# A down layer by Strassen's algorithm on pairs of token tiles, with the ninth tile at the end of every two steps

## The chip, the core and the metric

The kernel runs on one core of a Trainium2 chip. The metric is the device time of one execution in microseconds: 1561.91 us is the median of three runs (1558.73, 1561.91, 1562.32). Profiles are of one execution each. Engines are named as in the profile: PE is TensorE, DVE VectorE, ACT ScalarE, POOL GpSimd and SP the queue that issues most DMAs.

## The reference, cut to what matters

The kernel computes one layer of a streaming encoder: a pre-norm, one input projection, retention and sparse attention side by side, an output projection, and then the part that matters here:

```
mix = concat([o_ret, o_att]) @ w_out
h = x + rms_norm(mix, g_post_mix)
f = rms_norm(h, g_pre_ffn) @ w_up            # 1152 x 1024 @ 1024 x 4096
f = square(relu(f)) @ w_down                 # 1152 x 4096 @ 4096 x 1024, the down layer
y = h + rms_norm(f, g_post_ffn)
```

There are 1152 tokens: 1024 of a prompt (eight tiles of 128) and 128 of running streams (the ninth tile). All data are fp32.

## The kernel before, in words

Every fp32 matrix is split into a high part (a copy rounded by ScalarE to the fp32r format) and a low part (the difference, by VectorE or GpSimd), and each product is the sum of three matmuls: high by high, high by low, low by high (`three_products`, lines 387 to 391).

The up layer runs over 16 steps of 256 columns of `w_up` (`STEPS`, `FB`, `FC` = 2 blocks of 128). Within a step the eight prompt tiles are multiplied by Strassen's algorithm already: seven products of 12 matmuls into 128x512 banks, and 24 matmuls of 256 columns for the ninth tile (`odd_tile`). VectorE adds partial products and applies the squared ReLU (`squared`, L2538), ScalarE keeps copies (`kept`), and the result of the step, two blocks of 128 by 1152 tokens, is stored to a DRAM scratch `f_d` by ScalarE's queue (`store`, L2428). GpSimd makes the low halves of the `w_up` blocks and of their sums.

The down layer (`down_programs`, L2677) runs over the same 16 steps. In each, SP loads 256 rows of `w_down` into `raw_d` (L2710, 1 MB) and the step's rows `f_raw` (L2720); ScalarE rounds the weights (`weights_hi`, L2760, one operation of 128x2048) and the rows of three token tiles (`rows_hi`, L2769, 128x768); GpSimd makes the low weights (L2804) and VectorE the low rows (`rows_lo`, L2774). TensorE takes three groups of three tiles; one tile is two halves of 512 columns, two blocks and three products, 12 matmuls into a bank of 128x1024. There are four banks. VectorE adds each to the running sum `acc` of that tile (L2832; L2830 copies in step 0), and TensorE reuses a bank when its sum is taken. The order on each engine is fixed by hand; every wait is on a semaphore count.

After the last step each tile is finished: ScalarE squares and sums its rows (L2789), GpSimd forms the reciprocal root (L2808, L2811), VectorE multiplies by it and by the gain (L2838, or L2848 with L2854), the residual `h` is added (POOL L2816, DVE L2844), and SP stores the tile (L2751).

Of the kernel before, what the change touches and what calls it, by code (L numbers as in the profile page):

```python
# [134 lines left out]
def hybrid_layer_kernel(nc, a, o):  # L135
# [18 lines left out]
    f_d = nc.dram_tensor("f_scratch", [STEPS, P, FC, TOK], F32, kind="Internal").ap()  # L154
# [1858 lines left out]
FIRST = [0, 1, 6, 7]  # L2013
FIRST_PRODUCTS = 9
# [22 lines left out]
class Room:  # L2037
# [5 lines left out]
    def __init__(self, nc, stage, under):  # L2043
# [14 lines left out]
        self.wu = both("wu", 98304, [P, SLOTS, KH, P])  # L2058
        self.w_sum = at("w_sum", 139264, [P, 4, KH, P])

        hi, lo = 98304, 98304 + 20480
# [10 lines left out]
        self.wd = [[v[:, k * FB * DC:(k + 1) * FB * DC].rearrange("p (f n) -> p f n", f=FC) for k in range(2)] for v in flat]  # L2072
        self.f_out = [at(f"f_out{i}", 57344 + 9216 * i, [P, FC, TOK]) for i in range(2)]
        self.f_raw = [at("f_raw0", 57344 + 18432, [P, FC, TOK]), at("f_raw1", 57344, [P, FC, TOK])]
        self.dump = at("dump", 57344 + 27648, [P, D])
        self.acc = at("acc", 98304, [P, TILES, D])
        flat = [u[:].rearrange("p j c n -> p (j c n)") for u in self.xb]
        self.fT = [v[:, 0:2 * FC * GT].rearrange("p (b f n) -> p b f n", b=2, f=FC) for v in flat]
        flat = stage[:].rearrange("p b d -> p (b d)")
        self.kept = [flat[:, 512 * i:512 * (i + 1)] for i in range(3)]  # L2080
        self.fo = flat[:, 1536:1792]
# [317 lines left out]

def up_programs(nc, wide, paired, w_up, sem, ident, room, f_d):  # L2400
# [12 lines left out]
    keep_done, formed, squared_done = sem("ml_keep"), sem("ml_formed"), sem("ml_squared")  # L2413
# [8 lines left out]
    LOS = 4 * PT - PT + 2  # L2422

    def store(act, n):
        act.wait_ge(squared_done, 3 * (n + 1))
# [12 lines left out]
    def room_free(eng, n):  # L2438

        if n >= 2:  # L2440
            eng.wait_ge(f_stored[n % 2], 16 * (n // 2))
        else:
            eng.wait_ge(n_last, PT // 2)
            eng.wait_ge(c_lo, 2 if n == 0 else 3)

    def scalar(act):
# [11 lines left out]
        def corner(n, cells, src):  # L2458
            room_free(act, n)
            nc.scalar.activation(cells, src, ACT.Relu).then_inc(a_in, 1)  # L2460
            act.wait_ge(a_in, n + 1)
            nc.scalar.activation(cells, cells, ACT.Square).then_inc(f_act, 1)
# [8 lines left out]
        def first_step():  # L2471
# [12 lines left out]
            corner(0, f_out[0][:, 0, HT:SEQ], first[0])  # L2484
# [5 lines left out]
        def step(n):  # L2490
# [9 lines left out]
            nc.scalar.activation(kept[2], first[n % 2], ACT.Copy).then_inc(keep_done, 1)  # L2500
            if n == STEPS - 1:
                room.down_hi(act)
            if n + 1 < STEPS:
                for i in range(6):
                    split(n + 1, i)
            act.wait_ge(used, products_before(n) + 7)
            odd_rows(n)
            act.wait_ge(used, products_before(n) + 8)
            corner(n, f_out[n % 2][:, 1, 0:HT], first[n % 2])
# [13 lines left out]
        keep_odd(STEPS - 1)  # L2523

# [10 lines left out]
    def vector(dve):  # L2535
        def squared(cells, count):
            dve.wait_ge(formed, count)
            nc.vector.scalar_tensor_tensor(cells, cells, 0.0, cells, ALU.max, ALU.mult).then_inc(squared_done, 1)  # L2538

        def first_step():  # L2540
            out = f_out[0]
# [3 lines left out]
            for k, src in ((0, cross), (1, spare)):  # L2545
                dve.wait_ge(used, 2 * k + 2)
                dve.wait_ge(keep_done, k + 1)
                cells = out[:, k, 0:HT]
                nc.vector.tensor_tensor(cells, src, kept[k], ALU.add).then_inc(formed, 1)
                squared(cells, k + 1)  # L2550
            room.sums_lo(dve, 2)
            dve.wait_ge(used, 8)
            cells = out[:, 1, HT:SEQ]
            nc.vector.tensor_copy(cells, side).then_inc(formed, 1)
            squared(cells, 3)
            room.sums_lo(dve, 3)

        def step(n):
            out = f_out[n % 2]
# [3 lines left out]
            cells = out[:, 0, 0:HT]  # L2563
            nc.vector.tensor_tensor(cells, cross, kept[0], ALU.add).then_inc(formed, 1)  # L2564
            squared(cells, x11(n + 1))
# [4 lines left out]
            cells = out[:, 0, HT:SEQ]  # L2570
            nc.vector.tensor_tensor(cells, side, kept[2], ALU.add).then_inc(formed, 1)
            squared(cells, x12(n + 1))
            dve.wait_ge(used, products_before(n) + 6)
            dve.wait_ge(keep_done, keep5(n + 1))
            cells = out[:, 1, HT:SEQ]
            nc.vector.tensor_tensor(cells, first[n % 2], kept[1], ALU.add).then_inc(formed, 1)
            squared(cells, x22(n + 1))
# [8 lines left out]
        room.down_lo(dve)  # L2586
# [89 lines left out]

def down_programs(nc, wide, paired, a, rows, w_down, sem, room, half, f_d, hres, y_p, y_s):  # L2677


    Q = STEPS * GROUPS  # L2680
    OVER = products_before(STEPS - 1)
    raw_d, raw_f, fT, wd, acc = room.raw_u, room.f_raw, room.fT, room.wd, room.acc
    dn = [paired[0], wide[1], wide[0], paired[1]]
    raw_d = room.raw_u[:].rearrange("p c n -> p (c n)").rearrange("p (f n) -> p f n", f=FC)
    used, u_lo, u_sum, c_lo = sem("ml_product"), sem("ml_u_lo"), sem("ml_u_sum"), sem("ml_c_lo")
    formed, x21, fo_kept = sem("ml_formed"), sem("ml_x21"), sem("ml_fo_kept")
    f_stored = [sem("ml_f_stored0"), sem("ml_f_stored1")]
    d_in, d_hi, d_lo = sem("ml_d_in"), sem("ml_d_hi"), sem("ml_d_lo")
    f_in, f_hi, f_lo = [sem("ml_f_in0"), sem("ml_f_in1")], sem("ml_f_hi"), sem("ml_f_lo")
    dn_done, added = sem("ml_dn"), sem("ml_added")  # L2690
    h_out = [sem("ob_h_out0"), sem("ob_h_out1")]

    flat = room.raw_u[:].rearrange("p c n -> p (c n)")
    gain, junk = (flat[:, i * D:(i + 1) * D] for i in range(2))
    hb = [room.stage[:, 0], room.stage[:, 1], junk]
    squares, st = room.dump, room.fn_st
# [5 lines left out]
    ADDED = TILES * (STEPS - 1)  # L2702

    def weights_in(sp, n):
        if n == 0:
            sp.wait_ge(u_lo, splits_before(STEPS))
            sp.wait_ge(u_sum, 4 * (STEPS - 1))
        else:
            sp.wait_ge(d_lo, n)
        sp.dma_start(raw_d, down_rows(w_down, n * FB)).then_inc(d_in, 16)  # L2710

    def rows_in(sp, n):
        if n == 0:
            sp.wait_ge(c_lo, 4)
        elif n == 1:
            sp.wait_ge(f_stored[0], 16 * (STEPS // 2))
        else:
            sp.wait_ge(f_lo, GROUPS * (n - 1))
        sp.wait_ge(f_stored[n % 2], 16 * (n // 2 + 1))
        sp.dma_start(raw_f[n % 2][:], f_d[n]).then_inc(f_in[n % 2], 16)  # L2720

    def sync_first(sp):
        rows_in(sp, 0)
        weights_in(sp, 0)
        rows_in(sp, 1)

    def sync(sp):
        for n in range(1, STEPS):
            weights_in(sp, n)
            if n + 1 < STEPS:  # L2730
                rows_in(sp, n + 1)

        def finished(t):
            sp.wait_ge(*((y_done, t + 1) if t < 3 else (z_done, t - 2)))

        def residual_in(t):
            if t >= 3:
                finished(t - 3)
            sp.dma_start(hb[t % 3], hres[t * P:(t + 1) * P]).then_inc(h_in[t % 3], 16)
# [3 lines left out]
        sp.wait_ge(d_lo, STEPS)  # L2743
        sp.dma_start(gain, broadcast_row(a["g_post_ffn"])).then_inc(gain_in, 16)
        for t in range(3):
            residual_in(t)
        for t in range(TILES):
            finished(t)
            if t + 3 < TILES:
                residual_in(t + 3)  # L2750
            sp.dma_start(rows(y_p, y_s, t), acc[:, t]).then_inc(y_out, 16)  # L2751
        sp.wait_ge(y_out, 16 * TILES)

    def weights_hi(act, n):
        act.wait_ge(d_in, 16 * (n + 1))
        if n < 2:
            act.wait_ge(used, OVER + 3 + n)
        else:
            act.wait_ge(dn_done, TILES * (n - 1))
        nc.scalar.activation(wd[0][n % 2], raw_d, ACT.Copy).then_inc(d_hi, 1)  # L2760

    def rows_hi(act, q):
        n, g = divmod(q, GROUPS)
        act.wait_ge(f_in[n % 2], 16 * (n // 2 + 1))
        if q < 2:
            act.wait_ge(used, OVER + 1)
        else:
            act.wait_ge(dn_done, 3 * (q - 1))
        nc.scalar.activation(fT[0][:, q % 2], raw_f[n % 2][:, :, g * GT:(g + 1) * GT], ACT.Copy).then_inc(f_hi, 1)  # L2769

    def rows_lo(dve, q):
        n, g = divmod(q, GROUPS)
        dve.wait_ge(f_hi, q + 1)
        nc.vector.tensor_tensor(fT[1][:, q % 2], raw_f[n % 2][:, :, g * GT:(g + 1) * GT],  # L2774
# [156 lines left out]
```

## Time and profile before

| quantity | value |
|---|---|
| runs | 1558.73, 1561.91, 1562.32 us; median 1561.91 |
| profiled execution | 1557.19 us, its span 1555.3 us |
| mean granted TensorE clock | 0.987 |
| TensorE busy | 1495.5 us, 96% of the span, 7956 matmuls |
| VectorE, ScalarE, GpSimd busy | 857.7, 708.1, 575.2 us |
| down layer | from 1142.8 us to the end |

The profiled execution lies 1.9 us above its span, which runs from the first to the last instruction. A busy PE row adds up pipelined matmuls, so the distance between starts, not the length of a row, is the pace. The "idle before" of a row and the engine named behind it tell what the instruction waited for last.

### The profile page before, as it was taken

To read this page: it belongs to the slowest core of one execution; us is meant where nothing else is said; L and a number is where in the kernel's file an instruction comes from. 1 tells how busy PE (TensorE), PEld (TensorE's weight loads), DVE (VectorE), ACT (ScalarE), POOL (GpSimd) and SP (SyncE) were. 2 spreads that over 40 slices of the span, in tenths; PEclk is the share of its full clock that TensorE was granted. 3 is DMA by queue.
4 is the path that set the end of the run, shared out by engine and by line. 5 is a ranking of instruction groups with operands and counts; after the bars stand their busy time and mean duration, and the time that the engine had idled before them with its cause. 6 is when DMAs were issued, how large, how long until landed. Compare 5 with 4: busy or idle time off the path is not lost.

```text
span 1555.3 us, 22691 instructions
## 1 busy us (share of the span) xinstructions
PE 1495.5 (96%) x7956; PEld 1251.0 (80%) x7956; DVE 857.7 (55%) x1673; ACT 708.1 (46%) x1515; POOL 575.2 (37%) x509
## 2 busy tenths in 40 slices
PE   7998999999998999999999999999999999999994
PEld 6985787877777788978878888888888888888883
DVE  5278677777875555323574333342355555555557
ACT  5467577767676876624353333433322211121112
POOL 2311366656532541023455545554522122121215
PEclk9999999999998999999999999999999999999997
DMA  7310312121136542043312332233252231312216
GB/s 223 92 28 13 106 38 53 49 53 45 41 76 133 140 111 61 8 154 115 117 49 108 115 112 71 106 115 113 103 191 75 98 115 59 115 61 112 105 65 202
DMA packets 115304, 145.68 MB, mean 94 GB/s; under 512 B 46040, under 2 KB 93560, under 8 KB 110968
## 3 DMA queue, kind: packets, MB, share of 16 engines
q1 hardware_dynamic: 111120, 124.36, 25.7%
q10 hardware_dynamic: 4072, 19.88, 3.2%
q8 instruction: 64, 1.05, 0.3%
q14 instruction: 48, 0.39, 0.1%
HBM read 105.96 MB, written 38.25 MB: 93 GB/s over the span
## 4 chain that ended last, share of the span: by engine, by line
PE 63%; DVE 2%; ACT 2%; issue 2%; POOL 2%; SPq 1%; DMA 0%; POOLq 0%; ACTq 0%; DVEq 0%
PE wide L389 10%; PE wide L390 10%; PE wide L391 10%; PE paired L389 8%; PE paired L390 8%; PE paired L391 8%; PE paired L1984 4%; PE wide L1957 2%; PE paired L1968 2%; POOL acc L2816 0%; POOL ob_h L2322 0%; PE paired L2248 0%; DVE qT L1837 0%; SPq L1625 0%; DVE ob_mT_lo L2336 0%
## 5 line engine op out<-in xcount | busy, mean ns | idle before, releaser
L2804 POOL TENSOR_TENSOR aT_lo<-raw_u,aT_hi 128x2048 fp32r<-128x2048 f32 x16 | 73.8, 4613 | 294.7 <-ACT aT_hi L2760 294.7
L2769 ACT ACTIVATE xb_hi<-f_raw 128x768 fp32r<-128x768 f32 x48 | 40.7, 848 | 300.6 <-PE wide L391 153.7
L2145 POOL TENSOR_TENSOR wu_lo<-raw_u,wu_hi 128x512 fp32r<-128x512 f32 x64 | 86.5, 1371 | 164.5 <-ACT wu_hi L2140 164.5
L389 PE MATMUL paired<-w_hi,aT_hi 128*128 128x512 f32 x320 | 132.6, 414 | 1.4 <-PEq L424 1.4
L391 PE MATMUL paired<-w_hi,aT_lo 128*128 128x512 f32 x320 | 127.1, 397 | 0.0
L2832 DVE TENSOR_TENSOR acc<-wide,acc 128x1024 f32<-128x1024 f32 x68 | 83.3, 1224 | 79.0 <-PE wide L391 79.0
L390 PE MATMUL paired<-w_lo,aT_hi 128*128 128x512 f32 x320 | 126.6, 396 | 0.0
L2832 DVE TENSOR_TENSOR acc<-paired,acc 128x1024 f32<-128x1024 f32 x67 | 82.0, 1224 | 76.6 <-PE paired L391 76.6
L389 PE MATMUL wide<-aT_hi,xb_hi 128*128 128x512 f32 x288 | 112.2, 389 | 0.2 <-DVE acc L2832 0.2
L389 PE MATMUL paired<-aT_hi,xb_hi 128*128 128x512 f32 x288 | 112.1, 389 | 0.0
L391 PE MATMUL wide<-aT_hi,xb_lo 128*128 128x512 f32 x288 | 112.0, 389 | 0.0
L390 PE MATMUL paired<-aT_lo,xb_hi 128*128 128x512 f32 x288 | 112.0, 389 | 0.0
L390 PE MATMUL wide<-aT_lo,xb_hi 128*128 128x512 f32 x288 | 112.0, 389 | 0.0
L391 PE MATMUL paired<-aT_hi,xb_lo 128*128 128x512 f32 x288 | 112.0, 389 | 0.0
L1070 ACT ACTIVATE spare<-scores,sl_key 128x768 bf16<-128x768 f32 (+2 forms) x96 | 100.3, 1045 | 11.2 <-DVE sl_key L1176 3.8
L374 POOL TENSOR_TENSOR w_lo<-stage,w_hi 128x512 fp32r<-128x512 f32 (+1 forms) x50 | 64.4, 1304 | 100.1 <-ACT w_hi L369 100.1
L2145 POOL TENSOR_TENSOR wu_lo<-w_sum,wu_hi 128x512 fp32r<-128x512 f32 x60 | 90.1, 1532 | 0.0
L1199 DVE TENSOR_SCALAR_CACHE_REDUCE spare<-scores,sl_key 128x384 bf16<-128x384 f32 (+3 forms) x128 | 86.9, 679 | 4.6
L2564 DVE TENSOR_TENSOR f_out<-wide,stage 128x512 f32<-128x512 f32 x15 | 10.4, 691 | 126.6 <-PE wide L391 126.6
L389 PEld LDWEIGHTS paired<-w_hi,aT_hi 128*128 128x128 f32 x320 | 60.6, 189 | 18.2 <-issue 5.0
L1984 PE MATMUL paired<-vt,pT 128*128 128x64 f32 x576 | 72.9, 272 | 1.0 <-ACT pT L1741 0.6
L1984 PEld LDWEIGHTS paired<-vt,pT 128*128 128x128 f32 x576 | 70.0, 193 | 2.5 <-ACT pT L1741 1.2
(332 smaller groups left out, 4126.6 us busy)
## 6 DMA issues: line engine op xcount, KB each, us to landing
f_scratch<-f_out ACTq DMA_DIRECT2D x16, 1152.0 KB, 4.2
f_raw<-f_scratch SPq DMA_DIRECT2D x16, 1152.0 KB, 5.1
raw_u<-in_w_up SPq DMA_DIRECT2D x16, 1024.0 KB, 5.3
raw_u<-in_w_down SPq DMA_DIRECT2D x16, 1024.0 KB, 7.3
stage<-in_w_in SPq DMA_DIRECT2D x32, 256.0 KB, 3.3
stage<-mix_scratch SPq DMA_DIRECT2D x9, 512.0 KB, 4.1
h_scratch<-ob_h SPq DMA_DIRECT2D x9, 512.0 KB, 2.9
out<-acc SPq DMA_DIRECT2D x9, 512.0 KB, 5.0
```

What stands on the lines that cost most here:

```text
L374: self.nc.gpsimd.tensor_tensor(lo, raw, hi.bitcast(F32), ALU.subtract).then_inc(self.lo_done, 1)
L389: nc.tensor.matmul(out, lhs[0], rhs[0], start=first, stop=False, skip_group_check=onto)
L390: nc.tensor.matmul(out, lhs[0], rhs[1], start=False, stop=False, skip_group_check=onto)
L391: return nc.tensor.matmul(out, lhs[1], rhs[0], start=False, stop=last, skip_group_check=onto)
L1070: nc.scalar.activation(act_junk[:, 0:P * (t + 1)], score[t][:], ACT.Sign, scale=-1.0, bias=limit, accum_out=c_sum[:, n:n + 1]).then_inc(sl ...
L1199: nc.vector.tensor_scalar(dve_junk[:, 0:cells.shape[1]], cells, limit, None, ALU.is_ge, ALU.add, accum_out=c_sum[:, n:n + 1]).then_inc(sl_ ...
L1957: mm = nc.tensor.matmul(qk[u % 2][:, c0:c0 + w], qT[:, (t + 1) % 2, KV * m + g], kT[k][:, g, c0:c0 + w], start=(k == 0), stop=(k == 1))
L1984: mm = nc.tensor.matmul(po[:, h * HD:(h + 1) * HD], pT[:, n % 3, k * P:(k + 1) * P], vt[:, k0 + k, 64 * g:64 * g + 64], start=(k0 + k == 0 ...
L2145: self.nc.gpsimd.tensor_tensor(self.room.wu[1][:, s], self.source(i), self.room.wu[0][:, s].bitcast(F32), ALU.subtract).then_inc(self.lo_d ...
L2769: nc.scalar.activation(fT[0][:, q % 2], raw_f[n % 2][:, :, g * GT:(g + 1) * GT], ACT.Copy).then_inc(f_hi, 1)
L2804: nc.gpsimd.tensor_tensor(wd[1][n % 2], raw_d, wd[0][n % 2].bitcast(F32), ALU.subtract).then_inc(d_lo, 1)
L2832: nc.vector.tensor_tensor(acc[:, t], dn[d % 4][:], acc[:, t], ALU.add).then_inc(added, 1)
```

## The change

The down layer works on two old steps at a time (`d`, eight of them): 512 rows of `w_down`, as two blocks f = 0 and f = 1 of two chunks n each. Token tile k and tile k+4 are a pair. For a pair, the rows form a 2 by 2 matrix (tile by block f), the weights another (block f by left or right half), and Strassen's algorithm (Winograd's form) takes seven products instead of eight. Each product is six matmuls of 512 columns into one of four half-banks `a` to `d`; three half-banks are opened twice within a pair, and two sets of four alternate between pairs. The weight sums T1 to T4 are VectorE's (`weight_sum`); each of the seven weight blocks is rounded by ScalarE and completed by GpSimd on its own (128x1024). The row sums S1 to S4 are formed in the up layer by VectorE (`sums`, `last_sum`), and stored with the step: 3968 columns a step in place of 2304. The ninth tile comes at the end of each `d`, with 24 matmuls from B11, B21, B22 and T3, for which the up layer forms one more sum (`odd_sum`). VectorE adds 128x512 pieces to `acc` (seven for a pair, two for the ninth tile), one of them, shared by three quarters of the output, to `acc_u`; in the last `d` it is spread by three sums (`spread`). In the up layer ScalarE's `store(n - 1)` moves behind the third `kept` copy; in the last up step ScalarE and VectorE prepare the first weights and rows. The finishing order becomes tiles 0, 4, 1, 5, 2, 6, 3, 7, 8, and GpSimd adds seven of the nine residuals instead of three.

The core of the diff (index arithmetic, buffers and semaphore names left out):

```diff
     def vector(dve):       # up layer
         def step(n):
-            out = f_out[n % 2]
+            last_sum(n - 1)
...
-            squared(cells, x11(n + 1))
+            square("c11", cells, x11(n + 1))
+            odd_sum(n - 1)
             if n + 1 < STEPS:
                 add_weights(n + 1)
...
+            square("c12", a21, x12(n + 1))
+            if n == STEPS - 1:
+                room.down_lo(dve)
...
+            square("c22", cells, x22(n + 1))
+            if n == STEPS - 1:
+                room.down_sums(dve)
+            sums(n)
...
+LAST_STEP = STEPS // 2 - 1
+ODD_TILE = 4
+SPLIT_ORDER = ("B11", "B21", "T1", "T3", "T2", "T4", "B22")
+PRODUCTS = (("B11", A11C, "a"), ("T1", S1C, "b"), ("B21", A12C, "c"), ("T3", S3C, "d"), ("T2", S2C, "a"), ("B22", S4C, "b"),
+            ("T4", A22C, "d"))
...
     def sync(sp):
+        odd_rows_in(sp, 0)
+        for d in range(LAST_STEP + 1):
+            rows_in(sp, d, 2)
+            if d < LAST_STEP:
+                weights_in(sp, d + 1)
+            rows_in(sp, d, 3)
+            if d < LAST_STEP:
+                rows_in(sp, d + 1, 0)
+                rows_in(sp, d + 1, 1)
+                odd_rows_in(sp, d + 1)
...
     def scalar(act):
+        weights_hi(act, 0, "T4")
+        weights_hi(act, 0, "B22")
+        for u, (d, k) in enumerate(units):
+            if u + 1 < len(units):
+                rows_hi(act, u + 1)
+            if d < LAST_STEP:
+                for w in {1: ("B11", "B21"), 2: ("T1", "T3"), 3: ("T2", "T4"), ODD_TILE: ("B22",)}.get(k, ()):
+                    weights_hi(act, d + 1, w)
+            elif k != ODD_TILE:
+                sums(2 * k)
+                sums(2 * k + 1)
+        sums(TILES - 1)
...
     def vector(dve):       # down layer
+        weight_sum(dve, 0, "T4")
+        for u, (d, k) in enumerate(units):
+            if u + 1 < len(units):
+                rows_lo(dve, u + 1)
+            if d == LAST_STEP and 1 <= k < ODD_TILE:
+                normalize(2 * k - 2)
+                normalize(2 * k - 1)
+            if k != ODD_TILE:
+                add_pair(u, d, k)
+                if d == LAST_STEP:
+                    spread(u, k)
+            else:
+                add_odd(u, d, 0)
+                add_odd(u, d, 1)
+            if d < LAST_STEP:
+                for w in {1: ("T1", "T3"), 2: ("T2",), 3: ("T4",)}.get(k, ()):
+                    weight_sum(dve, d + 1, w)
+        normalize(6)
+        normalize(7)
         weigh(8)
+        residual(7)
         scaled_residual(8)
...
     def tensor(pe):
+            for w, j, name in PRODUCTS:
+                if k == 0:
+                    pe.wait_ge(d_lo, split_at(d, w))
+                if name in opened:
+                    pe.wait_ge(added, sums_before[u] + {"a": 1, "b": 2, "d": 4}[name])
+                else:
+                    bank_free(u, d, k, name)
+                chain(banks[k % 2][name], fT[k % 2], j, slot(d, w), name not in opened, True,
+                      name in opened).then_inc(dn_done, 1)
+                opened.add(name)
```

## Rows read from the trace of the kernel before

**Rows 1.** Page, part 2: busy tenths and granted clock in 40 slices.
```profile
PE   7998999999998999999999999999999999999994
...
PEclk9999999999998999999999999999999999999997
```

**Rows 2.** Windows, the down layer without its ends: busy us (x instructions), clock, DMA.
```profile
1155.00:1520.00 365.00, 365.00 (x1612) 302.24 (x1611) 202.40 (x179) 65.26 (x63) 66.06 (x18) 1.00 0.24 91
```

**Rows 3.** Timeline of PE: the down layer's first matmuls and its last (start, length).
```profile
1142.78 0.48 PE L389 MATMUL paired<-aT_hi,xb_hi 128*128 128x512 f32 x1
1143.09 0.40 PE L390 MATMUL paired<-aT_lo,xb_hi 128*128 128x512 f32 x1
...
1534.85 0.39 PE L391 MATMUL paired<-aT_hi,xb_lo 128*128 128x512 f32 x1
```

**Rows 4.** Timeline, one hand-over: the next tile's first matmul, then the eviction.
```profile
1501.91 0.39 PE L389 MATMUL paired<-aT_hi,xb_hi 128*128 128x512 f32 x1
...
1502.11 1.23 DVE L2832 TENSOR_TENSOR acc<-paired,acc 128x1024 f32<-128x1024 f32 x1 [1.50 <-PE paired L391]
```

**Rows 5.** Single lines of the kernel: min/median/max ns, first and last start.
```profile
L2774 DVE TENSOR_TENSOR xb_lo<-f_raw,xb_hi x48: 948/950/959, 1140.4 to 1521.6; 128x768 fp32r<-128x768 f32 x48
L2243 DVE TENSOR_TENSOR aT_lo<-x_sum,aT_hi x4: 2282/2830/3378, 786.8 to 812.9; 128x2048 fp32r<-128x2048 f32 x4
L2832 DVE TENSOR_TENSOR acc<-wide,acc x68: 1212/1225/1226, 1170.3 to 1541.5; 128x1024 f32<-128x1024 f32 x68
L1875 POOL TENSOR_TENSOR aT_lo<-stage,aT_hi x8: 2362/2378/2406, 520.0 to 581.2; 128x1024 fp32r<-128x1024 f32 x8
L2769 ACT ACTIVATE xb_hi<-f_raw x48: 832/849/850, 1133.8 to 1520.8; 128x768 fp32r<-128x768 f32 x48
L2789 ACT ACTIVATE dump<-acc x9: 1057/1061/1063, 1514.3 to 1546.2; 128x1024 f32<-128x1024 f32 x9
```

**Rows 6.** Timeline of POOL and DVE where both read SBUF at once.
```profile
799.00 3.42 POOL L2145 TENSOR_TENSOR wu_lo<-raw_u,wu_hi 128x512 fp32r<-128x512 f32 x2 [5.59 <-ACT wu_hi L2140]
801.19 1.78 DVE L2128 TENSOR_TENSOR w_sum<-raw_u 128x512 f32<-128x512 f32 x1
...
1133.95 4.61 POOL L2804 TENSOR_TENSOR aT_lo<-raw_u,aT_hi 128x2048 fp32r<-128x2048 f32 x1 [9.22 <-ACT aT_hi L2760]
1134.91 4.20 DVE L2538 SCALAR_TENSOR_TENSOR f_out<-f_out 128x512 f32<-128x512 f32 x1
```

**Rows 7.** Timeline of ACT and DVE in the last up step.
```profile
1131.47 0.60 ACT L2500 ACTIVATE stage<-paired 128x512 f32<-128x512 f32 x1 [1.85 <-PE paired L391]
...
1134.19 0.69 DVE L2571 TENSOR_TENSOR f_out<-paired,stage 128x512 f32<-128x512 f32 x1 [6.99 <-PE paired L391]
```

**Rows 8.** Windows: granted clock (the third number from the end) beside PE's busy time.
```profile
156.00:158.00 2.00, 2.00 (x9) 1.65 (x8) 0.50 (x1) 0.38 (x1) 0.34 (x2) 0.50 0.00 1
158.00:160.00 2.00, 2.00 (x9) 1.31 (x7) 1.01 (x3) 0.39 (x2) 0.64 (x4) 0.68 0.29 66
...
795.00:800.00 5.00, 5.00 (x27) 4.27 (x26) 3.72 (x4) 4.33 (x7) 1.00 (x1) 1.00 0.42 146
...
1538.00:1540.00 2.00, 0.00 (x0) 0.00 (x0) 2.00 (x3) 0.67 (x1) 0.76 (x2) 0.56 1.05 332
```

**Rows 9.** Timeline of PE: first matmul after each of two gaps.
```profile
155.46 0.56 PE L890 MATMUL ix_ps<-kiT_hi,iqS 128*128 128x272 f32 x1 [1.57 <-DVE kiT_lo L728]
...
794.78 1.09 PE L2248 MATMUL paired<-ident,ob_x 128*128 128x128 f32 x8 [2.28 <-DVE ob_x L2351]
```

**Rows 10.** Timeline of DVE at the end: neighbours, and its last instruction.
```profile
1544.93 1.22 DVE L2832 TENSOR_TENSOR acc<-paired,acc 128x1024 f32<-128x1024 f32 x1
1546.07 1.28 DVE L2854 SCALAR_TENSOR_TENSOR acc<-acc,fn_st,stage 128x1024 f32<-128x1024 f32 x1
...
1550.98 1.28 DVE L2854 SCALAR_TENSOR_TENSOR acc<-acc,fn_st,raw_u 128x1024 f32<-128x1024 f32 x1
```

**Rows 11.** Page, part 6: the weight load of the down layer, us to landing.
```profile
raw_u<-in_w_down SPq DMA_DIRECT2D x16, 1024.0 KB, 7.3
```

More of the change, by code:

```diff
@@ L2722, in sync_first @@
     def sync_first(sp):
-        rows_in(sp, 0)
+        rows_in(sp, 0, 0)
         weights_in(sp, 0)
-        rows_in(sp, 1)
+        rows_in(sp, 0, 1)
     def sync(sp):
[L2728 to L2739, printed above, removed]
+        odd_rows_in(sp, 0)
@@ L2741, in sync @@
         sp.wait_ge(h_out[0], 16 * 5)
         sp.wait_ge(h_out[1], 16 * 4)
[L2743 to L2751, printed above, removed]
+        sp.wait_ge(dn_done, products[place[LAST_STEP, 0]])
@@ L2752, in sync @@
+        sp.dma_start(gain[:], broadcast_row(a["g_post_ffn"])).then_inc(gain_in, 16)
+        for i in range(3):
+            residual_in(i)
+        for i, t in enumerate(finals):
+            finished(i)
+            if i + 3 < TILES:
+                residual_in(i + 3)
+            sp.dma_start(rows(y_p, y_s, t), acc[t]).then_inc(y_out, 16)
         sp.wait_ge(y_out, 16 * TILES)
[L2754 to L2757, printed above, removed]
-        else:
-            act.wait_ge(dn_done, TILES * (n - 1))
-        nc.scalar.activation(wd[0][n % 2], raw_d, ACT.Copy).then_inc(d_hi, 1)
@@ L2905, in down_programs, with chain, bank_free @@
-    room.down_hi, room.down_lo = down_hi, down_lo
+        def chain(out, rows, j, weights, opens, closes, onto):
+            for n in range(2):
+                mm = three_products(nc, out, [v[:, n, j * P:(j + 1) * P] for v in rows], [v[:, n] for v in weights],
+                                    opens and n == 0, closes and n == 1, onto)
+            return mm
+        def bank_free(u, d, k, name):
+            q = pair(d, k)
+            if q < 2:
+                if name == "b":
+                    pe.wait_ge(*((a_in, STEPS - 1) if q == 0 else (fo_read, STEPS)))
+                elif name == "d":
+                    pe.wait_ge(*((formed, 3 * STEPS - 1) if q == 0 else (fo_kept, STEPS)))
+                elif name == "c":
+                    pe.wait_ge(*((formed, 3 * STEPS - 1) if q == 0 else (a_in, STEPS)))
+                return
+            before = sums_before[place[divmod(q - 2, 4)]] + {"a": 5, "b": 6, "c": 4, "d": 7}[name]
+            if k == 0 and name in "cd":
+                before = sums_before[place[d - 1, ODD_TILE]] + (2 if name == "c" else 1)
+            pe.wait_ge(added, before)
```

479 lines of the change are left out of this document (306 added, 173 removed).

## The prediction

> **What bounds the kernel now.** I read the page's 40 slices first: TensorE is at 9 tenths in all but the first slice and the last, at full clock [rows 1]. The busy row of the down layer is the same: 365.00 of 365 us busy between 1155 and 1520 us, while VectorE is busy 202, ScalarE 65 and GpSimd 66 us [rows 2]. Third, the matmuls themselves: the first of the down layer starts at 1142.78 and the last at 1534.85, and there are 16 steps x 9 tiles x 12 = 1728, so one starts every 392.07/1727 = 0.227 us [rows 3]. (The 0.39 us of a row is pipelined; the pace is what counts.) From the last start to the span's end are 20.4 us, in which VectorE and the stores finish. So the stretch that the change rewrites is 1555.3 - 1142.78 = 412.5 us long: TensorE alone for 392, then a tail.
>
> **What the change does to TensorE.** A pair of tiles over two old steps had 48 matmuls and gets 7 products x 6 = 42; the ninth tile keeps 24. Eight steps of 4 x 42 + 24 = 192 make 1536: 192 fewer, 192 x 0.227 = 43.6 us. Pure pace is 1536 x 0.227 = 348.7 us; a product takes 1.36, a pair 9.53, the ninth tile 5.45 us.
>
> The rows give 0.227 us per 512 columns. The Trainium skill (TensorE: Matmul & The Clock Gate, "Wait — 56ns, not 53.3ns?") states 215.7 ns, by which the saving would be 41.4 us as an estimate. No run here is that quick, and the row decides.
>
> **Durations used for the new operations.** The consumer of a product starts 0.2 us after the next product does (1501.91 to 1502.11) [rows 4]. VectorE: a sum over 128x512 takes 0.69 us, over 128x768 0.95, over 128x2048 2.28 undisturbed, so by the line through them 1.2 us for 1024 columns and 2.0 us for the 1792 of a pair's rows [rows 5, 7]. ScalarE: 0.85 us for 768, 1.06 for 1024, hence 1.7 for 1792. GpSimd: 2.38 us for 1024 [rows 5]. Neighbours in one queue start 0.08 us before the predecessor's end [rows 10].
>
> One disturbance matters. A VectorE operation that reads two SBUF tiles and a GpSimd subtraction don't overlap: the squaring at 1134.91 took 4.20 instead of 0.69 us, ending 0.55 after GpSimd's 4.61 us one; at 799 to 803 us the two engines take turns strictly (a VectorE sum issued while GpSimd's pair of subtractions runs takes 1.78 instead of 0.69) [rows 6]. Evictions from PSUM don't suffer: 68 of them lie within 1.212 to 1.226 us [rows 5] though GpSimd's subtractions ran beside some. I apply turns to all two-tile VectorE sums; the other end, no waiting at all, is kept for the range.
>
> **The up layer: no cost.** Four sums of 0.69 and one small one a step go to VectorE, behind its last squaring, and ScalarE's store moves past the third copy. VectorE waits for TensorE for most of a step; TensorE needs only its third eviction early, and that is issued ahead of the new sums. GpSimd's splits slip by some 2 us into the next step, and with them SP's weight load, while VectorE has about 2 us before the last product asks. Without that cover it would be up to 2 us a step; I take 0, and no gain either, since no wait goes away. The store grows from 1152 to 1984 KB but lands a step before its buffer is reused.
>
> **Entering the down layer.** Zero is the start of the last up step, 1120.15. The third copy came at 11.3, the fifth product's eviction at 14.0 [rows 7], and the first down matmul at 22.6. Now: ScalarE splits B11 (12.3 to 13.4), pair 0's rows (to 15.0), B21 (to 16.0). VectorE's squaring waits for GpSimd's B11 until 15.8, ends 16.3; GpSimd takes B21 to 18.7; then VectorE pair 0's low rows to 20.6, T1 to 21.7, and only then the sixth product's eviction, 22.3, for which the last up product waits (due 19.4). In turns follow squaring, T3 (26.5), T2 (27.6), S1, S3 (31.1), S2 (34.0), S4, the odd sum, T4 (36.2). ScalarE splits T4, B22 and pair 1's rows (39.9). GpSimd, on T4 and B22, holds VectorE until 42.1, so pair 1's low rows end at 44.0 and pair 0's first eviction, queued behind them, at 44.6. TensorE has to reuse that bank for its fifth product; three products then end the pair at 48.7, where 22.6 + 9.5 = 32.1 was due: 16.6 us. TensorE has then idled about 12 us in one piece, and the clock matters. After 2.28 us without a matmul, at 794.78, it was still granted 1.00 [rows 8, 9]; between 1538 and 1540, with no matmul since 1535.2, it read 0.56. After the sparse stretch before 155.46 it stood at 0.50, the 1.2 GHz level, and rose within the 0.68 of 158 to 160: 2.54 x 0.50 + 2 x 0.32 = 1.9 us lost after that restart [rows 8, 9]. I charge that once per long gap. Entry: 18.5 us; without turns 4.8.
>
> **Seven step boundaries.** Zero is the ninth tile's start. T4's sum waits for pair 3's seventh eviction (0.2 to 0.9) and GpSimd's T2 split (1.0): 1.0 to 2.1. ScalarE splits T4 to 3.2, and next pair 0's rows, queued behind, to 4.8. GpSimd has T4's low half until 5.6, so the low rows run 5.6 to 7.5. TensorE was ready at 5.45: 2.1, with restart 2.2 us, times 7 = 15.4. Without turns 1.4 each, 9.8.
>
> **Inside a step.** VectorE's order is next rows, then evictions, so the fifth product of each pair (5.45 after its start) needs rows plus one eviction. Ordinarily ScalarE ends at 1.9, the rows at 4.0, the eviction at 4.6: hidden. After pair 1, T1 and T3 come in front (0.8 to 3.1), the rows end at 5.1, the eviction at 5.7: 0.3 us, times 7 = 2.1, if the next weights have landed. SP's list (pair 2's rows, both weight loads, pair 3's rows, then the next step's first rows) waits only on splits of two units before, so rows land a unit early. VectorE does about 32 us of work in a step of 46; it doesn't become the bound.
>
> **The last step.** After pair 0 three sums spread the shared product (ends 1.6, 2.2, 2.8), ScalarE squares tiles to 4.05 (1.06 + the accumulator read) and only then splits pair 2's rows (5.7), VectorE their low part (7.8) and two normalizations of 1.28 (10.2), all ahead of the first eviction (10.8). Due 5.45: 5.4 us, for pairs 1 and 2; for pair 3, with the short odd rows ahead, 3.5. Together 14.3, and by the same rows some 4.7 for the clock after three such gaps (1.9, 1.9 and half of it): 19.0 (14.3 if it holds).
>
> **The tail.** From the ninth tile's start the last eviction ends at 6.3, the normalizations at 7.5 and 8.7, weigh at 10.0, residual at 11.4; GpSimd's residual goes between (to 13.8), the last sum ends at 15.0. From VectorE's last end to the span's end are 1555.3 - 1552.26 = 3.0 us [rows 10]: 18.0, and 12.6 after TensorE's end. Before it was 20.1, since there VectorE entered with three evictions behind; without turns 9.8.
>
> **Sum.** 348.7 + 18.5 + 15.4 + 2.1 + 19.0 + 12.6 = 416.3 against 412.5: +3.8 us. The profiled execution took 1557.19, 1.9 more than its span; it would take 1561.0. The three runs' median is 1561.91, 4.7 above that, so I predict 1565.7 us.
>
> **Rivals.**
> *No turns.* The locked operations were of other tiles; if the down sums overlap GpSimd freely, 348.7 + 4.8 + 9.8 + 2.1 + 19.0 + 9.8 = 394.2, -18.3 us: 1543.6. For it: the 48 row subtractions of the down layer were never disturbed (948 to 959 ns [rows 5]); against it, GpSimd was idle then, and the 128x2048 subtraction of the same kind did stretch to 3.38. Chance 0.16.
> *All covered.* Evictions never hold TensorE: 348.7 + 20.1 = 368.8, -43.7: 1518. It needs VectorE to evict before it splits the next rows, which its order forbids. 0.03.
> *Weights land late (slower).* Two loads of 1 MB go out when GpSimd has finished B22, 2.3 us into pair 0; one took 7.3 us median [rows 11], two beside row loads perhaps 10 to 14. If they land x us after pair 1's start, GpSimd's B11 and B21 end at x + 5.9 and T1 must wait from x = 4.4 on; each further us costs 7 x 1 us. At x = 6.3 that is +13.3 on the forecast, +17: 1579. For it: 3.9 MB move in one pair and a half; against it, one load beside 1152 KB of rows needed 7.3 us, and x = 4.4 leaves these two 11.6. 0.19.
> *Each short chain restarts.* The first matmul after a wait was followed after 0.31 instead of 0.227 us [rows 3]; 256 chains x 0.08 = 20 us: 1586. Against it, 12-matmul chains with satisfied waits keep 0.227. So the saving would not be had. 0.05.
>
> **Numbers.** The forecast's case has 0.57, its own range 1555 to 1575. About 0.3%, 5 us, is what can be told from no change. Its case spreads to 0.08 faster, 0.33 same, 0.16 slower. With the first two rivals 0.27 faster; with the last two 0.40 slower; 0.33 same. The range of 8 in 10 goes from part of the no-turns case, 1543, to the late weights, 1580.
>
> **What will show it.** The down layer has 1536 matmuls at 0.227. One gap of about 12 us stands before pair 0's fifth product and seven of about 2.2 us before each step's first, the latter released by VectorE's row subtraction and not by a DMA; in the last step gaps of 5.4, 5.4 and 3.5; 12.6 us from the last matmul to the end. Low rows of a pair at 2.0 us everywhere would kill the turns; T1 released by the weights' DMA would prove the late load; a wait in the up layer would prove the first cover wrong.

## The result and the profile after

The changed kernel took 1576.81 us, median of four runs (1575.01 to 1578.45), the kernel before 1560.74 on the same chip. The ratio is 1.0103 [1.0085, 1.0121]: slower by 16 us. The forecast was 1565.7, slower by 3.8, with a range of 1543 to 1580. The profiled execution took 1578.45 us with a span of 1576.7, 21.4 more than the span before.

The page's part 2 of the changed kernel, against [rows 1]: TensorE's busy tenths and the granted clock in 40 slices.

```profile
PE   7998999999998999999999999999969999999975
...
PEclk9998999999999999999999999999979999999987
```

A slice is 39.4 us, and the first down matmul starts at 1150.0. The 30th slice holds the entry: a 6, with the clock at 7; the 39th has a 7. From the 31st to the 38th both rows read 9, as in [rows 1], and what costs most lies in just these: tenths of a slice are too coarse for it.

What TensorE waited for from 1100 us to the end (engine, tile and line <- releaser: us in total, times, longest):

```profile
PE paired L389 <- DVE aT_lo L2915: 14.5, 7, 2.1
PE paired L389 <- DVE acc L3010: 13.5, 3, 5.1
PE paired L389 <- DVE acc L3007: 11.6, 1, 11.6
PE paired L389 <- DVE f_out L2642: 2.7, 1, 2.7
```

Four lines, and they are the schedule of the prediction: seven step boundaries released by the row subtraction (L2915), three waits in the last step and one at the entry, released by evictions, and the last up product that waits for VectorE's eviction. No DMA is among the releasers. The kernel before had none of these; its TensorE is busy throughout [rows 2].

The timeline of TensorE at those places (start, us, instruction, in brackets the idle time before it and who ended it); the first row is the up layer's gap of [rows 9], in code that the change left alone:

```profile
796.21 1.09 PE L2271 MATMUL paired<-ident,ob_x 128*128 128x128 f32 x8 [2.27 <-DVE ob_x L2374]
...
1145.43 0.51 PE L389 MATMUL paired<-aT_hi,wu_hi 128*128 128x512 f32 x1 [2.68 <-DVE f_out L2642]
...
1210.90 0.50 PE L389 MATMUL paired<-aT_hi 128*128 128x512 f32 x1 [2.08 <-DVE aT_lo L2915]
...
1257.24 0.50 PE L389 MATMUL paired<-xb_hi,aT_hi 128*128 128x512 f32 x1 [2.08 <-DVE aT_lo L2915]
...
1519.01 0.80 PE L389 MATMUL paired<-aT_hi,wu_hi 128*128 128x512 f32 x1 [5.14 <-DVE acc L3010]
1519.61 0.63 PE L390 MATMUL paired<-aT_lo,wu_hi 128*128 128x512 f32 x1
1520.03 0.63 PE L391 MATMUL paired<-aT_hi,wu_lo 128*128 128x512 f32 x1
1520.46 0.63 PE L389 MATMUL paired<-aT_hi,wu_hi 128*128 128x512 f32 x1
...
1563.03 0.39 PE L391 MATMUL paired<-aT_hi,wu_lo 128*128 128x512 f32 x1
```

Behind the wait of 5.14 us, matmuls start 0.427 us apart (1520.03 to 1520.46) where 0.227 is normal. The list of waits doesn't count that: TensorE is busy, at half speed. Windows of the same kernel show it (a:b, length, PE busy, PEld, DVE, ACT, POOL, granted clock, DMA share, GB/s): 4.5 us behind the waits at the first, second, third and last step boundary, the stretch of the entry's wait, and the layer without its ends, to be held against [rows 2].

```profile
1210.90:1215.40 4.50, 4.50 (x20) 3.73 (x21) 4.50 (x4) 0.67 (x1) 2.20 (x1) 1.00 0.75 246
1257.24:1261.74 4.50, 4.50 (x13) 3.54 (x14) 4.50 (x4) 0.94 (x1) 2.20 (x1) 0.63 0.76 246
1305.20:1309.70 4.50, 4.50 (x13) 3.54 (x14) 4.50 (x4) 0.67 (x1) 2.21 (x1) 0.62 0.74 247
...
1497.00:1501.50 4.50, 4.50 (x13) 3.58 (x14) 4.50 (x4) 0.67 (x1) 2.19 (x1) 0.62 0.63 204
...
1160.00:1167.00 7.00, 0.00 (x0) 0.00 (x0) 4.47 (x2) 2.50 (x2) 4.65 (x2) 0.50 0.62 239
...
1155.00:1535.00 380.00, 344.16 (x1432) 277.85 (x1430) 270.61 (x304) 113.06 (x97) 154.59 (x63) 0.95 0.39 136
```

All seven boundaries have the same wait of 2.08 us. After the first the clock stayed at 1.00 and 20 matmuls went through in 4.5 us; after the other six it fell to the lower of its two levels and 13 went through. Summed over the spacings of neighbouring matmuls, the excess over 0.227 that is half speed and not a wait comes to 10.5 us at six boundaries, 2.8 behind the entry's wait, 1.8 behind the 2.68 us wait, 7.0 in the last step: 22.1 us in the stretch that the prediction covers. It charged 1.9 + 4.7 = 6.6. Some 0.1 us of each of these is the slow first spacing of any restart, which the first boundary has as well. The length of a step tells the clock alone: from one boundary's first matmul to the next it is 46.34 us where the clock held (1210.90 to 1257.24) and 47.93 to 47.97 in the five that began at half speed, 1.6 us for each, 9.7 for six.

### The profile page after: what moved, and what is told of

Same layout as the page of the kernel before. It is cut to its first block, busy times and chain, and to the rows that moved or that the text cites. A ratio compares the mean times of both kernels' runs of the same rounds, so it can differ in the third digit from the quotient of the medians.

```text
span 1576.7 us, 22978 instructions
## 1 busy us (share of the span) xinstructions
PE 1480.3 (94%) x7764; PEld 1230.8 (78%) x7764; DVE 1005.4 (64%) x1881; ACT 753.8 (48%) x1547; POOL 671.3 (43%) x553
## 4 chain that ended last, share of the span: by engine, by line
PE 57%; DVE 7%; issue 3%; ACT 3%; SPq 1%; POOL 1%; DMA 0%; DVEq 0%; ACTq 0%; POOLq 0%
PE wide L389 9%; PE wide L391 9%; PE wide L390 9%; PE paired L389 7%; PE paired L391 6%; PE paired L390 6%; PE paired L1984 4%; PE wide L1957 2%; PE paired L1968 2%; DVE t_sum L2929 2%; DVE aT_lo L2915 1%; DVE wu_lo L2915 1%; ACT aT_hi L2909 1%; DVE acc L3010 1%; DVE acc L3038 0%
## 5 line engine op out<-in xcount | busy, mean ns | idle before, releaser
L3010 DVE TENSOR_TENSOR acc<-wide,acc 128x512 f32<-128x512 f32 x116 | 79.7, 687 | 48.9 <-PE wide L391 48.9
L2977 POOL TENSOR_TENSOR aT_lo<-t_sum,aT_hi 128x1024 fp32r<-128x1024 f32 x24 | 64.9, 2711 | 95.1 <-ACT aT_hi L2891 95.1
L389 PE MATMUL paired<-aT_hi,wu_hi 128*128 128x512 f32 x232 | 93.6, 403 | 11.0 <-DVE acc L3010 8.4
L390 PE MATMUL paired<-aT_lo,wu_hi 128*128 128x512 f32 x232 | 92.1, 397 | 0.0
L391 PE MATMUL paired<-aT_hi,wu_lo 128*128 128x512 f32 x232 | 92.0, 397 | 0.0
L389 PE MATMUL wide<-aT_hi,wu_hi 128*128 128x512 f32 x192 | 76.5, 398 | 0.0
L390 PE MATMUL wide<-aT_lo,wu_hi 128*128 128x512 f32 x192 | 75.9, 396 | 0.0
L391 PE MATMUL wide<-aT_hi,wu_lo 128*128 128x512 f32 x192 | 75.9, 395 | 0.0
L1867 POOL TENSOR_TENSOR near<-bias,scores 128x2048 f32<-128x2048 f32 (+1 forms) x8 | 34.4, 4302 | 92.8 <-DVE mn L1809 72.8
L391 PEld LDWEIGHTS paired<-w_hi,aT_lo 128*128 128x128 f32 x320 | 60.2, 188 | 14.0
```

Source lines behind the costliest of these rows:

```text
L389: nc.tensor.matmul(out, lhs[0], rhs[0], start=first, stop=False, skip_group_check=onto)
L390: nc.tensor.matmul(out, lhs[0], rhs[1], start=False, stop=False, skip_group_check=onto)
L391: return nc.tensor.matmul(out, lhs[1], rhs[0], start=False, stop=last, skip_group_check=onto)
L1867: nc.gpsimd.tensor_tensor(near[:, t % 2, :, 2 * P - w:], bias[:, :, 2 * P - w:], repeated(mask[t][:, P * (t + 1) - w:], 1, HEADS), ALU.add ...
L2977: nc.gpsimd.tensor_tensor(s[1], source[w] if w in source else t_sum[w][:], s[0].bitcast(F32), ALU.subtract).then_inc(d_lo, 1)
L3010: nc.vector.tensor_tensor(cells, bank, cells, ALU.add).then_inc(added, 1)
```

## The experiments

Two theories stood against each other after this. **Clock:** each wait costs its idle time and a stretch at 1.2 GHz behind it, and the 22 us of half speed, of which the prediction charged 6.6, are the missed part. **Pace:** VectorE and GpSimd have too much to do in the down layer; take away one wait and another of the same size comes up. The first four kernels ran on one chip beside the kernel before (1559.06 us, median of 31 runs), each timed ten times.

### Rows of the next pair ahead of T4

ScalarE splits the next step's first rows before T4, and so VectorE's row subtraction starts before GpSimd has T4's low half.

```diff
-            if u + 1 < len(units):
+            if u + 1 < len(units) and k != ODD_TILE:
                 rows_hi(act, u + 1)
...
                 for w in {1: ("B11", "B21"), 2: ("T1", "T3"), 3: ("T2", "T4"), ODD_TILE: ("B22",)}.get(k, ()):
+                    if w == "T4":
+                        rows_hi(act, u + 2)
                     weights_hi(act, d + 1, w)
```

> ScalarE splits the next step's first pair of rows ahead of T4 instead of behind it; nothing else moves. Theory (the seven waits of 2.1 us come from that queue order, and the slow matmuls behind six of them come from the waits): all seven gaps vanish, 7 x 2.3 us with their restarts, and 6 x 1.75 us of half-speed matmuls with them, 26.5 us: 1576.8 becomes 1550. Rival (T4's sum or the weights are as late as the rows, so a wait takes the place of the one removed): the gaps shrink to about 1.4 us and the clock still falls: 1570 or more.

1557.83 us, ratio 0.9979 [0.9963, 0.9994]: 19 us below the changed kernel, 8 short of what I wrote. TensorE's waits from 1100 us on:

```profile
PE paired L389 <- DVE acc L3012: 20.2, 14, 5.1
PE paired L389 <- DVE acc L3009: 11.6, 1, 11.6
PE paired L389 <- DVE f_out L2642: 2.3, 1, 2.3
```

The seven waits of 2.08 on L2915 are gone. A shorter one came up in each step, at the fifth product of the step's first pair: VectorE does the second pair's rows ahead of the first pair's evictions, as it did before the edit, and TensorE now comes to that product 2.1 us earlier. Timeline of VectorE and TensorE in that kernel, and the clock behind it:

```profile
1345.55 2.74 DVE L2915 TENSOR_TENSOR wu_lo<-w_all,wu_hi 128x1792 fp32r<-128x1792 f32 x1 [2.05 <-ACT wu_hi L2909]
...
1348.20 0.68 DVE L3012 TENSOR_TENSOR acc<-paired,acc 128x512 f32<-128x512 f32 x1
1348.81 0.68 DVE L3012 TENSOR_TENSOR acc<-wide,acc 128x512 f32<-128x512 f32 x1
1349.03 0.47 PE L389 MATMUL paired<-aT_hi 128*128 128x512 f32 x1 [0.83 <-DVE acc L3012]
```

```profile
1349.03:1353.53 4.50, 4.50 (x20) 3.73 (x21) 3.15 (x6) 0.06 (x1) 0.00 (x0) 1.00 1.02 416
```

0.83 us of idle time did not touch the clock. So the boundaries gave back 15.6 us of idle spacing (7 x 2.23, the wait and the slow first spacing behind it) and 10.5 of half speed, and took 7.2 for the new wait (six times 0.99 and once 1.27): 18.9 by the trace, 19.0 by the medians. Both theories have a part: a wait did come up behind the one removed, at less than half its size and without the clock.

### The same waits, filled with matmuls

TensorE runs nine matmuls whose results nothing uses ahead of each step's first rows. They fill the wait and take nothing of it away.

```diff
         for u, (d, k) in enumerate(units):
+            if d >= 1 and k == 0:
+                bank_free(u, d, k, "a")
+                pe.wait_ge(d_lo, split_at(d, "T2"))
+                for _ in range(9):
+                    nc.tensor.matmul(banks[0]["a"], room.fT_odd[0][:, 0, 0:P], slot(d, "T2")[0][:, 0], start=True, stop=True)
             pe.wait_ge(f_lo, u + 1)
```

> Nine extra matmuls of 512 columns, results overwritten, are issued in front of each of the seven waits for the rows: 2.04 us of work in a gap of 2.08. The wait stays. Theory (half speed behind the gaps comes from TensorE being idle): granted clock 1.00 at all seven boundaries, first product still released by the row subtraction, 6 x 1.75 us less: about 1566. Rival (the slow matmuls belong to the new step's operands or to other engines' load): still half speed in most steps, 1577 or a little more.

1565.84 us, 1.0043 [1.0028, 1.0058]: 11.0 us below the changed kernel by the medians, 9.4 by the ratios; the clock at six boundaries was worth 9.7 to 10.5 in the trace of the changed kernel. Timeline of TensorE at one boundary and at the next, and the window behind the first:

```profile
1348.64 2.20 PE L3111 MATMUL paired<-aT_hi,wu_hi 128*128 128x512 f32 x9
1350.89 0.50 PE L389 MATMUL paired<-xb_hi,aT_hi 128*128 128x512 f32 x1
...
1397.29 0.50 PE L389 MATMUL paired<-aT_hi 128*128 128x512 f32 x1
```

```profile
1350.89:1355.39 4.50, 4.50 (x20) 3.69 (x21) 4.50 (x4) 0.67 (x1) 2.21 (x1) 1.00 0.72 241
```

The real work starts as late as before: from one boundary to the next all six steps take 46.36 to 46.40 us (1350.89 to 1397.29 above), what the one step with a 2.08 us wait and a held clock took in the changed kernel. So at the boundaries the kernel is quicker by the clock alone. This is the run that shows the cause: the same delay, no idle TensorE, no half speed, and the time comes back in that size. Not all of the 11.0 us is the boundaries': in this profile the clock also held behind the waits of 2.28 and 2.27 us at the start and the end of the up layer, which the edit doesn't touch, and in the changed kernel it fell behind both. What is left between this run and the kernel before is the delays themselves, with the entry and the last step.

### T4's low half behind the rows

GpSimd waits with T4 until VectorE has the next rows' low part: the other side of the turn.

```diff
                 pool.wait_ge(d_hi, split_at(d, w))
+                if d >= 1 and w == "T4":
+                    pool.wait_ge(f_lo, place[d, 0] + 1)
```

> GpSimd's low half of T4 waits until VectorE has the next pair's low rows; queue orders are unchanged. Theory (the two engines take turns when both read two SBUF tiles): the 128x1792 row subtraction at the boundary falls from 2.74 to 2.0 us, the gap from 2.08 to about 1.35 us: 5 us less, and up to 10.6 us more if the clock then holds: 1561 to 1572. Rival (the subtraction is long by itself): duration, gap and time unchanged, 1577.

1566.06 us, 1.0039 [1.002, 1.0058]. The boundary's wait fell from 2.08 to 1.36, and L2915 from 2.74 us to 2.03. The changed kernel at one boundary, and this run at the same one:

```profile
1348.83 2.41 POOL L2977 TENSOR_TENSOR aT_lo<-t_sum,aT_hi 128x1024 fp32r<-128x1024 f32 x1 [2.25 <-ACT aT_hi L2891]
1350.38 2.74 DVE L2915 TENSOR_TENSOR aT_lo<-w_all,aT_hi 128x1792 fp32r<-128x1792 f32 x1 [2.72 <-ACT aT_hi L2909]
```

```profile
1348.07 2.03 DVE L2915 TENSOR_TENSOR aT_lo<-w_all,aT_hi 128x1792 fp32r<-128x1792 f32 x1 [2.72 <-ACT aT_hi L2909]
...
1350.15 0.50 PE L389 MATMUL paired<-xb_hi,aT_hi 128*128 128x512 f32 x1 [1.36 <-DVE aT_lo L2915]
1350.24 2.41 POOL L2979 TENSOR_TENSOR aT_lo<-t_sum,aT_hi 128x1024 fp32r<-128x1024 f32 x1 [5.97 <-DVE aT_lo L2915]
```

So the turn is worth 0.7 us at a boundary (2.74 - 2.03), what the prediction put as 2.1 with turns and 1.4 without. After 1.36 us of idle time the clock held at all seven. Seven times 0.72 and 10.5 are 15.5; the kernel gained 10.8. In every other step a new wait of 1.4 us on an eviction (L3012) stands in the third pair: three with 4.7 us of spacing, 3.8 more than the short waits that stood there, which brings the trace's sum to 11.7. The Trainium skill (SBUF — State Buffer, "Who interferes with whom") states that a VectorE instruction with two SBUF inputs and a GpSimd one that reads SBUF exclude each other for a whole instruction. The rows agree: the same subtraction takes 2.74 us with GpSimd's beside it and 2.03 with GpSimd's behind it, and in the first case it ends 1.88 us after GpSimd's end at 1351.24.

### The last step's squares behind the rows, and its normalizations between the evictions

ScalarE splits the rows before it squares the finished tiles, and VectorE normalizes them between the evictions, behind the first four, which TensorE's fifth to seventh products wait for.

```diff
-            elif k != ODD_TILE:
-                sums(2 * k)
-                sums(2 * k + 1)
+            elif k >= 1:
+                sums(2 * k - 2)
+                sums(2 * k - 1)
...
-            if d == LAST_STEP and 1 <= k < ODD_TILE:
-                normalize(2 * k - 2)
-                normalize(2 * k - 1)
...
             add(c22, b["d"], u, 3, False)
+            late = d == LAST_STEP and k >= 1
+            if late:
+                normalize(2 * k - 2)
             add(acc_u[k], b["a"], u, 4, zero)
             add(c12, b["b"], u, 5, zero)
+            if late:
+                normalize(2 * k - 1)
```

> In the last double step ScalarE splits the next rows before it squares the finished tiles, and VectorE normalizes between its evictions instead of ahead of them. Theory (gaps of 5.1, 5.1 and 3.2 us come from that order): gaps of about 1 us or less, 10 to 12 us less, and most of the 6 us at half speed behind them: 1560 to 1566. Rival (VectorE has 10.5 us of work per pair of 9.5 us and stays late anyway): gaps of 3 us or more, 1571 or more.

1564.06 us, 1.003 [1.0014, 1.0046]: 12.8 us less. Of the three waits of 5.14, 5.13 and 3.22 two are left, the second without half speed:

```profile
1523.85 0.50 PE L389 MATMUL paired<-aT_hi 128*128 128x512 f32 x1 [3.50 <-DVE acc L3010]
...
1536.14 0.50 PE L389 MATMUL paired<-aT_hi,wu_hi 128*128 128x512 f32 x1 [0.82 <-DVE acc L3010]
```

Idle time and clock are taken from another stretch than in the first two runs; the boundaries kept their 14.5 us of waits, and the clock fell at six of seven.

### The entry reordered

Unit 0's evictions go ahead of the up layer's last sums; the last up eviction goes ahead of the first splits; ScalarE splits T4, B22 and pair 1's rows before it stores.

```diff
-            if n == STEPS - 1:
-                room.down_lo(dve)
...
+                room.down_lo(dve)
                 room.down_sums(dve)
+                return
...
             add(c22, b["d"], u, 3, False)
+            if u == 0:
+                rows_lo(dve, 1)
+                room.late_sums()
```

> Entry alone reordered: unit 0's C22 eviction goes ahead of the first splits, T4 is summed early, the S sums and the odd ones come after unit 0's first four evictions and pair 1's rows. Theory (the stall at A22 of 2.7 us idle and the 11.6 us behind unit 0 are the turns of VectorE and GpSimd, and each leaves the clock halved): the A22 stall with its half-speed stretch goes (4.4 us), and of the 11.6 us with its half-speed stretch about 10 us go; total about 15 us below the changed kernel, 1560 to 1564 us. Rival (the entry is bound by how much VectorE and GpSimd have to do before pair 1, whatever the order): the 11.6 us only move to pair 1's later operands, total 1572 to 1578. The seven boundaries stay at 2.08 us each in both.

1576.70 us, 1.0107 [1.0081, 1.0133]: nothing, where I had expected 15. (The kernel before had 1559.58 on this chip; this run and the next three were timed four times each.) TensorE's waits of 2.7 and 11.6 us were replaced by these:

```profile
1152.74 0.50 PE L389 MATMUL wide<-xb_hi,aT_hi 128*128 128x512 f32 x1 [1.62 <-POOL xb_lo L2984]
1156.07 0.51 PE L389 MATMUL paired<-aT_hi 128*128 128x512 f32 x1 [1.67 <-POOL aT_lo L2984]
1162.49 0.79 PE L389 MATMUL wide<-aT_hi 128*128 128x512 f32 x1 [4.75 <-POOL aT_lo L2984]
...
1174.22 0.50 PE L389 MATMUL paired<-aT_hi,wu_hi 128*128 128x512 f32 x1 [1.72 <-DVE acc L3014]
1187.74 0.79 PE L389 MATMUL paired<-aT_hi 128*128 128x512 f32 x1 [3.69 <-DVE acc L3014]
```

The evictions are early, and now GpSimd's weight halves are late: pair 0 needs all seven of them, and the rows and sums that VectorE does in the same microseconds make one of them take its turn. Timeline of both engines, the last half before TensorE's 4.75 us wait ends:

```profile
1157.43 2.80 DVE L2921 TENSOR_TENSOR wu_lo<-w_all,wu_hi 128x1792 fp32r<-128x1792 f32 x1 [1.26 <-ACT wu_hi L2915]
1160.16 3.42 DVE L2585 TENSOR_TENSOR f_out<-a,f_out 128x512 f32<-128x512 f32 x2
...
1158.31 4.13 POOL L2984 TENSOR_TENSOR aT_lo<-raw_d,aT_hi 128x1024 fp32r<-128x1024 f32 x1
```

So this order only moved the wait, as the pace theory has it. That no order can do better at the entry isn't shown, and the next run does better.

### Evictions ahead of the next rows

The first edit, and in every pair the first four evictions ahead of the next pair's row subtraction.

```diff
-            if u + 1 < len(units):
+            if k == ODD_TILE and u + 1 < len(units):
                 rows_lo(dve, u + 1)
...
             add(c22, b["d"], u, 3, False)
+            rows_lo(dve, u + 1)
```

> The boundary edit of the rows-first run, and in every pair the first four evictions ahead of the next rows' splits. Theory (the smaller wait left there, 0.75 us idle at the next pair's fifth product, is PSUM that an eviction gives back late): it goes at all seven places, 7 times about 1 us, and what is left is the entry and the last step: 1548 to 1552 us. Rival (the splits that are now later hold back the next pair's first product): a gap of 1 to 2 us comes back at each boundary, and the total is 1558 to 1566.

1544.79 us, 0.9905 [0.989, 0.992], another 13 us down. TensorE's waits:

```profile
PE paired L389 <- DVE acc L3012: 11.9, 3, 4.9
PE paired L389 <- DVE acc L3009: 3.9, 1, 3.9
PE paired L389 <- DVE f_out L2642: 2.3, 1, 2.3
PE wide L389 <- POOL aT_lo L2979: 2.3, 1, 2.3
PE paired L389 <- DVE wu_lo L2915: 2.1, 3, 0.8
PE paired L389 <- DVE aT_lo L2915: 1.1, 3, 0.5
```

Between the entry and the last step 3.2 us of waits are left (the last two lines), all below a microsecond. I had not counted on the entry: its 11.6 became 3.9 and 2.3, because here VectorE evicts pair 0 as soon as it has finished T4's sum and keeps the sums where they were. With the half speed behind the waits the entry costs 12.4 us here, 19.2 in the changed kernel and 18.7 with the reorder made for it: the pace is no fixed bound there either.

### All together, and without the entry's part

> The rows-first edit, the entry reorder and the last-step reorder together. Theory (the three lie in different stretches and each takes its own gaps and the half-speed stretch behind them): the gains add up: 19 + 15 + 12.7 us = 47 below the changed kernel, 1528 to 1534 us. Rival (TensorE ahead of time at one place waits at the next, since VectorE and GpSimd set the pace): less than two thirds of the sum, 1545 us or more.

Rows first, the entry and the last step: 1546.67 us, 0.9914 [0.99, 0.9929]. It fell where I had put the rival, but not for the rival's reason. The three gains measured alone are 19.0, 0.1 and 12.8, 31.9 in all; 1576.8 - 31.9 = 1544.9. The gains add up to within 2 us; it is the entry's 15 that were never there.

> All of the edits: rows first, evictions first in every pair, the entry reorder, and in the last step the normalisation behind the rows and behind the last sum. Theory: as the combined run, less another 7 us at the boundaries and some 3 in the last step, 1516 to 1526 us, with a mean granted clock of 0.98 or more. Rival (evictions first and the rest hold each other up): not below the combined run.

The evictions first in every pair as well, and the last step's second normalization behind the pair's last eviction: 1535.55 us, 0.9844 [0.9829, 0.9859]. Below the combined run by 11, and 10 above the range that I gave, again by the entry.

> The evictions-first kernel with the late normalisations of the last step added, and the entry left as the change has it. The evictions-first run lost 19.2 us to gaps and half speed in its last step, the run with all edits 8.2. Theory (the entry reorder is worth nothing: its waits only moved from VectorE's evictions to GpSimd's weight halves): the last step's 11 us alone make up the difference between those two runs and some 2 us more, 1532 to 1536 us, not above the run with all edits. Rival (the entry reorder does give something once evictions go first): 1537 to 1541.

Evictions first and the last step's edit as in the run with all of them, the entry as the change has it: 1535.78 us, 0.9861 [0.9839, 0.9883] (before, on that chip, 1559.16). The same as with the reordered entry, as expected if that part is worth nothing. Both are 22 to 24 us faster than the kernel before and 41 faster than the changed kernel, by order alone: no instruction was taken away.

## Why the prediction was right in its sign and 11 us short

The median was 11 us above the forecast; profile against profile it is 17.6 (21.4 against 3.8). By the prediction's own terms, in us:

| term | forecast | in the profile after |
|---|---|---|
| pace, 1536 matmuls | 348.7 | 348.2 |
| entry, idle | 16.6 | 14.6 (2.84 + 11.77) |
| entry, clock | 1.9 | 4.6 |
| seven boundaries, idle | 15.4 | 15.6 |
| seven boundaries, clock | 0 | 10.5 |
| inside a step | 2.1 | 2.2 |
| last step, idle | 14.3 | 14.0 |
| last step, clock | 4.7 | 7.0 |
| tail | 12.6 | 13.4 |
| sum | 416.3 | 430.1 |

Idle terms here are the excess of a spacing over 0.227, so some 0.15 us above the idle time that the profile prints. The clock of the boundaries is 9.7 when taken from the length of the steps.

**What held.** The pace, and 192 matmuls fewer. The waits: each is at its place, with the releaser named, and all idle terms are within 2 us of their forecasts. The turns: L2915 took 2.02 to 4.22 us, not 2.0 everywhere, so *no turns* is refuted, and the run with T4's low half behind the rows puts the turn at 0.7 us a boundary, as forecast. *Weights land late* is refuted: no wait of TensorE, VectorE, ScalarE or GpSimd in the down layer ends with a DMA. *Each short chain restarts* is refuted by the pace. *All covered* needed VectorE to evict before it splits; the change doesn't, and the run that does is 32 us faster than the change, at 1544.79.

**What failed.** The sentence "I charge that once per long gap", with its reason, that after 2.28 us without a matmul the clock was still 1.00. The mechanism was right for the entry and the last step, and its size was set to zero for the boundaries. It rested on one case seen once [rows 9]. In the changed kernel the same gap, at 796.21 in code that nobody touched, was followed by half speed. Filling the boundaries' waits took 1.6 us off every step that had begun at half speed, 9.7 for six, where the table has 10.5. The entry's and the last step's clock were undercharged by 2.7 and 2.3: the 2.68 us wait had no charge, and a stretch behind a longer wait cost 1.7 to 2.8 us, not 1.9. Together the clock was undercharged by 15.5.

**The up layer** was put at no cost. Its one charge is the half speed behind the wait at 796.21, 1.6 us, and that isn't the change's: at the same wait the clock held in three other kernels that have the change. The changed kernel was also 1.4 us late before the up layer began; the matmul behind that wait starts anywhere from 793.0 to 799.1 us in the eleven profiles. So the 17.6 are 15.5 of clock, less 1.7 by which the other terms of the table stay below their forecasts, 1.2 of slow spacings behind waits at full clock that no term holds, and these 1.6 and 1.4; that is 0.4 too much, and it has no name. The medians miss by less than the profiles, because the forecast added 4.7 us to get from the profile to the median, and the changed kernel's median lies 1.6 below its profile: 17.6 - 4.7 - 1.6 = 11.3.

**What was luck.** The time lies inside the range, but the range did not foresee the reason. Its upper end of 1580 was set by the late weights, which did not come; the forecast's own case ended at 1575, below the 1576.81 measured. And 6 of the 17.6 us are hidden by the step from profile to median.

## What to carry to other kernels

When a change puts a short, regular wait in front of TensorE, price it twice: the idle time, and a stretch at half speed behind it, here 1.6 us for 2.1 us idle. One place where the clock survived a gap isn't a price of zero; look at several, or take both ends into the range. And look first at the order in each engine's queue: what TensorE needs soonest (the eviction that frees its bank, the next rows) ahead of what it needs a pair later turned 16 us of loss into 23 of gain with the same instructions.

## What the runs showed of the hardware

The clock's answer to a wait of about 2 us isn't settled by the wait. The wait of 2.27 to 2.28 us in the first up step stands in every one of the eleven profiles, in unchanged code: the clock held in four (the kernel before, the filled one, T4's low half late, the entry reordered) and halved in seven. The windows of 4.5 us behind it, in the entry's kernel and in that of the last step:

```profile
798.65:803.15 4.50, 4.50 (x24) 3.88 (x25) 3.47 (x3) 4.05 (x6) 0.50 (x1) 1.00 0.49 171
```

```profile
793.32:797.82 4.50, 4.50 (x17) 3.72 (x18) 3.49 (x3) 4.07 (x6) 0.52 (x1) 0.62 0.50 173
```

Of 21 boundary waits of 2.06 to 2.08 us (three kernels, seven each) 17 were followed by half speed: six, six and five of seven. From the first up step on, no wait of up to 1.72 us was, in any of the runs, and every one from 2.68 us up was. Between 1.87 and 2.28 us both occur, and length doesn't order them: 1.88 us held in the combined kernel and 1.89 us fell in the last one; 2.26 us held in two kernels. Ahead of the up layer, where groups of 64-column matmuls stand between the long ones, shorter waits were followed by half speed too: 1.11 us in the kernel before (below, with the window behind it) and 1.08 us in the run with all edits.

```profile
417.58 0.49 PE L1457 MATMUL wide<-qkT 64*128 64x128 f32 x4 [1.11 <-ACT qkT L1036]
```

```profile
418.70:422.10 3.40, 3.40 (x10) 2.66 (x9) 3.18 (x8) 0.76 (x4) 1.51 (x3) 0.50 0.00 0
```

At the first boundary, where the clock held in all three kernels, the wait's length and releaser and the work before it were the same as at the others; what decides is left open. A stretch at half speed cost 1.1 to 2.9 us, and in several runs it began one to four matmuls after the restart and not with it (at 1257.24 above, four more matmuls go at the quick pace).
